# Sparse attention in a streaming encoder step: the meta keys' transpose gets its own place in the order of work

**Profile.** How to read it: one execution, slowest core, us unless ns; L and a number is a source line. 1 busy time by engine, 2 the same in 40 slices (tenths; PEclk the granted TensorE clock), 3 DMA queues, 4 the chain that set the end, 5 groups by cost and what they waited for, 6 DMA issues and landing times. The chain is left out here.

```text
span 2631.0 us, 51593 instructions
## 1 busy us (share of the span) xinstructions
PE 2531.8 (96%) x18852; PEld 2482.8 (94%) x18852; DVE 1543.8 (59%) x3476; ACT 977.1 (37%) x1957; POOL 747.2 (28%) x526
## 2 busy tenths in 40 slices
PE   8999999999999999999989987999999999999995
PEld 8999999999989999999987877999899999999995
DVE  5444444444464899999546575556744444444446
ACT  5333333333354653222534574113633333333333
POOL 3433333333311122122201221221143333333334
PEclk9999999999999999999989899999999999999998
DMA  3111111111222112232130002431011111111121
GB/s 115 49 48 48 48 48 48 48 48 48 67 67 57 29 41 74 90 98 92 58 101 1 9 1 87 138 99 34 17 49 49 48 48 48 48 48 48 48 64 67
DMA packets 150366, 149.37 MB, mean 57 GB/s; under 512 B 20785, under 2 KB 137105, under 8 KB 150241
## 3 DMA queue, kind: packets, MB, share of 16 engines
q1 hardware_dynamic: 146784, 134.48, 16.8%
q10 hardware_dynamic: 3456, 13.17, 1.2%
HBM read 123.82 MB, written 23.79 MB: 56 GB/s over the span
## 5 line engine op out<-in xcount | busy, mean ns | idle before, releaser
L611 PE MATMUL ffn_ps<-ffn_xh,ffn_wh 128*128 128x268 f32 x2240 | 640.0, 286 | 0.0
L612 PE MATMUL ffn_ps<-ffn_xl,ffn_wh 128*128 128x268 f32 x2240 | 639.8, 286 | 0.0
L613 PE MATMUL ffn_ps<-ffn_xh,ffn_wl 128*128 128x268 f32 x2240 | 639.8, 286 | 0.0
L459 POOL TENSOR_TENSOR ffn_wl<-ffn_raw,ffn_wh 128x512 fp32r<-128x512 f32 x240 | 304.3, 1291 | 510.4 <-ACT ffn_wh L455 510.4
L611 PEld LDWEIGHTS ffn_ps<-ffn_xh,ffn_wh 128*128 128x128 f32 x2240 | 422.0, 188 | 0.0
L612 PEld LDWEIGHTS ffn_ps<-ffn_xl,ffn_wh 128*128 128x128 f32 x2240 | 421.4, 188 | 0.0
L613 PEld LDWEIGHTS ffn_ps<-ffn_xh,ffn_wl 128*128 128x128 f32 x2240 | 421.2, 188 | 0.0
L72 PE MATMUL ffn_ps<-ffn_hid_hi,ffn_wh 128*128 128x268 f32 x1408 | 405.6, 288 | 0.4 <-DVE y L727 0.3
L73 PE MATMUL ffn_ps<-ffn_hid_lo,ffn_wh 128*128 128x268 f32 x1408 | 404.2, 287 | 0.0
L74 PE MATMUL ffn_ps<-ffn_hid_hi,ffn_wl 128*128 128x268 f32 x1408 | 402.5, 286 | 0.0
L731 DVE TENSOR_TENSOR y<-y,ffn_ps 128x268 f32<-128x268 f32 x640 | 265.7, 431 | 144.4 <-PE ffn_ps L74 143.8
(11 more groups left out here) (349 smaller groups left out, 4594.2 us busy)
## 6 DMA issues: line engine op xcount, KB each, us to landing
ffn_raw<-in_ffn_wu SPq DMA_DIRECT2D x22, 1024.0 KB, 5.4
ffn_raw_dn<-in_ffn_wd SPq DMA_DIRECT2D x22, 1024.0 KB, 4.9
ffn_raw<-in_ffn_wg SPq DMA_DIRECT2D x20, 1024.0 KB, 5.3
ixp_raw<-in_w_in SPq DMA_DIRECT2D x39, 512.0 KB, 3.8
spill<-y ACTq DMA_DIRECT2D x24, 536.0 KB, 2.7
mo_sig<-spill SPq DMA_DIRECT2D x64, 134.0 KB, 3.3
y_spill<-y SPq DMA_DIRECT2D x4, 1072.0 KB, 5.7
y<-y_spill SPq DMA_DIRECT2D x4, 1072.0 KB, 9.5
```

The costliest lines, as they stand in the source:

```text
L459: pool.tensor_tensor(self.operand(self.w_lo, idx, idx >= 14), self.source(idx), self.operand(self.w_hi, idx, idx >= 14).bitcast(F32), ALU. ...
L611: pe.matmul(out, hi[:, k, :], x_hi[:, k, :], start=k == 0 and o in (0, 1, 2), stop=False, skip_group_check=True)
L612: pe.matmul(out, hi[:, k, :], x_lo[:, k, :], start=False, stop=False, skip_group_check=True)
L613: mm = pe.matmul(out, lo[:, k, :], x_hi[:, k, :], start=False, stop=k == 3, skip_group_check=True)
```

**Old kernel.**

| What | Value |
|---|---|
| Median of 3 runs | 2631.19 us (2622.23 to 2634.53) |
| The profiled execution | span 2631.0 us |
| TensorE matmul, busy in the span | 2531.8 us (96%) |
| VectorE, busy | 1543.8 us (59%) |
| ScalarE, busy | 977.1 us (37%) |
| GpSimd, busy | 747.2 us (28%) |

**Task.**

```python
def dsa_block(q, qi, wi, qpos, k, v, ki, kpos, topk, slopes):
    ...                                   # the topk best keys of each query: sel_pos, valid
    s = jnp.einsum('bqhgd,bqkhd->bqhgk', qg, ks).astype(jnp.float32) * (A_HEAD_DIM ** -0.5)
    s = s - slopes... * dist              # ALiBi
    s = jnp.where(valid[:, :, None, None, :], s, NEG_INF)
    p = jax.nn.softmax(s, axis=-1).astype(vs.dtype)
    o = jnp.einsum('bqhgk,bqkhd->bqhgd', p, vs)
    return o.reshape(B, Q, A_Q)
```

**Change tried.** In `order`, the meta transpose is a part of its own, M. It was done inside T of a block's last unit. It now stands one unit later: behind the scores of the unit two ahead and before T of the next block's first unit; between the old place and the new one lie V of the unit before the last and the next S. ScalarE's copy moves with it, and the numbering of the two banks follows the new order.

```diff
@@ pass_order
             att.append(("S", n + LOOK))
             if (n + LOOK) % HEADS == 3 and (n + LOOK) // HEADS + 1 < att_blocks:
                 att.append(("Q", (n + LOOK) // HEADS + 1))
+        if n >= 1 and n % HEADS == 0:
+            att.append(("M", n // HEADS - 1))
         if n < units:
             att.append(("T", n))
         if n >= 1:
@@ mixers
             n_turn += (key_tiles(units[n][0]) + 3) // 4
-            if with_meta(n):
-                turn_at["M", units[n][0]] = n_turn
-                n_turn += 1
+        elif what == "M" and blocks[n][3]:
+            turn_at["M", n] = n_turn
+            n_turn += 1
@@ TensorE
-                    if with_meta(n):
-                        x = turn_at["M", b]
-                        pe.wait_ge(meta_done, prompt_units(n))
-                        pe.wait_ge(t_done, x - 1)
-                        pe.transpose(ps_t[x % 2][:, 0:m], meta[0:m, b % 2, :], c.ident[0:m, 0:m]).then_inc(t_mm, 1)
+
+                def turn_meta(b):
+                    m = blocks[b][1]
+                    x = turn_at["M", b]
+                    pe.wait_ge(meta_done, prompt_units(HEADS * b + HEADS - 1))
+                    pe.wait_ge(t_done, x - 1)
+                    pe.transpose(ps_t[x % 2][:, 0:m], meta[0:m, b % 2, :], c.ident[0:m, 0:m]).then_inc(t_mm, 1)
...
+                    elif what == "M" and blocks[n][3]:
+                        turn_meta(n)
@@ ScalarE
-                    if with_meta(n):
-                        x = turn_at["M", b]
-                        act.wait_ge(t_mm, x + 1)
-                        if b >= 1:
-                            act.wait_ge(o_mm, summed[HEADS * b - 1])
-                        act.activation(meta_t[:, 0:m], ps_t[x % 2][:, 0:m], ACT.Copy).then_inc(t_done, 1)
+
+                def keep_meta_turned(b):
+                    m = blocks[b][1]
+                    x = turn_at["M", b]
+                    act.wait_ge(t_mm, x + 1)
+                    if b >= 1:
+                        act.wait_ge(o_mm, summed[HEADS * b - 1])
+                    act.activation(meta_t[:, 0:m], ps_t[x % 2][:, 0:m], ACT.Copy).then_inc(t_done, 1)
...
+                    elif what == "M" and blocks[n][3]:
+                        keep_meta_turned(n)
```

**Effect.** The kernel now needs 0.68% less time.

| | before | after |
|---|---|---|
| Median, us | 2627.49 (2622.23 to 2634.53, 4 runs) | 2611.13 (2610.76 to 2613.24, 4 runs) |
| Ratio, 95% interval | | 0.9932 (0.9906 to 0.9957) |
| Profiled execution, span | 2631.0 us | 2609.4 us |
| Granted TensorE clock, mean over that span | 0.979 | 0.984 |

By the ratio the change makes the kernel 0.68% faster; the two medians are 0.62% apart, inside the interval. The profile before was taken from one of its slower executions (2631.0 against a median of 2627.5), so the difference of the two spans, 21.6 us, is more than the difference of the medians, 16.4 us.

A forecast was written before the change was run, and what follows sets the result against it. TensorE was taken to bound the attention stretch, busy 240.88 of 270 us. From 2631.2 us, less 15.7 of waits, plus 5 and 3 given back, less 3 for the clock, came 2620.5, predicted as 2621 us, range 2611 to 2632.

The forecast's parts named there:

- the credit for the clock: Behind the waits at the meta transpose, TensorE's granted clock would be higher, saving 3 us over all blocks.
- what is given back at other waits: Put back: 5 us where scores wait for VectorE's peaks, 3 us where the next transposes' second bank needs ScalarE's copy.
- What bounds the stage, and what is removed: TensorE bounds the attention stretch; its meta transpose waits, 13.8 us for VectorE's copy and 1.9 for the bank, are covered.
- Work and instructions stay the same: Whole kernel: the change was said to leave work and instructions as they were; no time was put on it.
- The starting time: The time of the kernel before from which the sum began, 2631.2 us.
- within 0.5%: Outcome for the whole kernel: its time stays within 0.5% of the kernel before; chance 0.63.
- The way to slower: Nine block boundaries wait for VectorE as before and for the bank too, 8 us: 2639 us; slower by over 0.5%: 0.03.

**Why the prediction was too small.**

The main cause of the measured outcome: the transpose of a block's meta keys no longer makes TensorE wait for VectorE's last copy. Those waits were 13.8 us in the profile before and are zero after; with the last head's columns copied to another tile, so that the transpose of the old order had nothing of that head to wait for, the kernel took 2611.6 us, ratio 0.9930 (0.9908 to 0.9952), against 2611.1 and 0.9932 (0.9906 to 0.9957) for the change. Two terms of the prediction's sum failed: the credit for the clock was too small (3 us, against about 6.5), and what is given back at other waits was counted too high (8 us, against 4.8).

- **What bounds the stage, and what is removed: right.** The prediction named TensorE's waits at the meta transpose, 13.8 us for VectorE's copy and 1.9 for the bank, and both are gone from the trace after. That the head before's values and the next scores cover the wait is seen in a kernel that moves only the meta transpose and leaves the recurrence's and the norm's parts where they were: near 1567 us VectorE's copy was done 2.4 us behind the last head's transposes, and the meta transpose still had no idle time before it. A test bears it out: with the last head's copy made 1.95 us later in every block, the kernel with the old place lost 22.4 us, the one with the new place 7.5. The Trainium skill's page "PSUM — Partial Sum Buffer", section "Engine vs sequencer instructions", says that matmuls start and complete in program order; the 3.19 us before the transpose at 1582 us, with ready value matmuls behind it, agree.
- **What is given back: counted too high.** The prediction put 5 us at the peaks and 3 us at the bank behind the meta transpose, 8 in all. The traces show 2.0 us more at the peaks (7.5 to 9.5), 4.0 us at ScalarE's copy of the meta transpose, and 1.2 us less at the copy of a block's outputs: 4.8 in all.
- **The clock: the term most mis-sized.** The prediction credited 3 us, as the clock was low at other places too; but nearly all of the low clock between the first and the last transpose of a block's outputs stood at waits for the meta transpose (next point). Between the first and the last transpose of a block's outputs the same 1609 matmul records took 222.3 us before and 213.8 after, at a granted clock of 0.92 and 0.96: 8.5 us, nearly as much as the 9.3 us of idle time. Behind the waits at 1473, 1509 and 1582 us the clock was 0.50, 0.69 and 0.57 over 8 us; behind the same three blocks after, 0.82, 1.00 and 0.93. These two executions overstate it somewhat. Over single runs the kernel before took 2622.0 us at a mean granted clock of 0.984 (median of nine) and 2627.2 at 0.982 (median of eight), an estimate of 2.6 us for each 0.001. Its median clock over 29 runs was 0.982, that of the change's four runs 0.9845, which makes about 6.5 us by the clock, and leaves about 10 for the idle time. With 4.8 us given back and 6.5 from the clock the prediction's sum would read 15.7 - 4.8 + 6.5 = 17.4 us, against 16.4 measured.
- **What brings the clock down: shown in part.** The section "What's actually happening" of the Trainium skill's page "TensorE: Matmul & The Clock Gate" says that the clock is set by how busy the engine has been; the windows behind the waits at 1473, 1509 and 1582 us agree. 24 us at 0.50 with TensorE busy throughout, in a kernel that keeps the meta transpose at its old place and only shifts the recurrence's and the norm's parts, don't. That the waits at the meta transpose have a part in it is borne out twice. Of the seven stretches of low clock between the first and the last transpose of a block's outputs in the kernel before, six begin during a wait at the meta transpose or within 2 us behind it. And with VectorE's copy made later by 1.95 us the median clock over runs fell from 0.9815 to 0.977 with the transpose at the old place; at the new place it stayed at 0.985. They are not the whole cause: behind the wait of 1.67 us at 1447 us the clock stayed at 1.00, and in the kernel after it fell where TensorE had waited 1.66 us for the peaks, with 3.08 us for fourteen value matmuls at 1562 us (1.67 at the full clock). What else decides when it falls stays open.
- **"Work and instructions stay the same": true, but the order of the rest did not.** Ten more parts in the list shift where the recurrence's and the norm's parts fall. The prediction didn't see it, though it follows from the list's length: 44 of these 91 parts came one part later. With that shift alone, the meta transpose at its old place, the wait for the copy fell from 13.8 to 7.8 us and the kernel took 2624.6 us, ratio 0.9975 (0.9950 to 1.0000); with the move alone and no shift, 2612.2 us, 0.9945 (0.9921 to 0.9970). Both act on the same wait, so the shift adds little once the transpose has moved, if anything.
- **The starting time.** The sum began at 2631.2 us, the median of three runs; with a fourth run it is 2627.5, and over 29 further runs 2626.4. So the forecast of 2621 us was too high by some 4 us for its start, and by 6 for its gain (10 us against 16.4). The time, 2611.1, lies at the very low end of the range, and "within 0.5%", held likeliest, was not what came.
- **The way to slower** (every boundary waits as before, and for the bank too) did not come: the wait for VectorE's copy is gone from the trace, and the new waits for ScalarE's copy are 4.0 us.

**What to carry to other kernels.**

Where an in-order TensorE waits for a small copy, look for ready work of its own behind the wait and put it ahead. Here the waits of 15.7 us went whole, and 4.8 us came back at other waits. Beside it, price the clock: add up what the matmuls took in the windows behind such waits against the same matmuls at full clock, since that can come near the waits themselves (here 8.5 us of busy time beside 9.3 of idle time, in two single executions). And where a list spaces other work by its own length, a new entry moves that work as well; place the entry after the spacing if only its own move is wanted.

**What the runs showed of the hardware that was not expected.**

- Waits of 1.39, 3.06 and 3.19 us on TensorE were followed by a granted clock of 0.50, 0.69 and 0.57 over the next 8 us (at 1473, 1509 and 1582 us of the kernel before), though TensorE was busy 7.6 to 7.9 of those 8 us. The length of the wait alone doesn't decide it: behind 1.67 us at 1447 us of the same trace the clock stayed at 1.00.

```profile
1447.00:1455.00 8.00, 7.88 (x66) 7.31 (x67) 4.88 (x22) 5.96 (x13) 3.23 (x3) 1.00 0.00 0
```

- The half clock can last for 24 us while TensorE has no idle time at all (1408 to 1432 us in the trace of the kernel with only the recurrence's and the norm's parts shifted).
- Runs of one unchanged program spread from 2621.2 to 2651.4 us (29 runs) and follow their mean granted clock, from 0.984 down to 0.973. Twelve other runs of it spread from 2620.9 to 2634.1 us, twelve of the kernel without the wait for the last head's copy from 2605.2 to 2615.3; whether the second really spreads less is not shown.
